# Old window rows copied in eight pieces, and second-half token operands made behind the fifth product

## The edit

The copy of the window rows becomes eight transfers, one for each sample, issued when units 3, 5, ... 17 begin. The constants and the small pooling-memory copy are issued ahead of them, without the wait for unit 3. The tables place the second-half operands at the end of a unit's fifth product (sums 8 and 9 in units 3 and 4, splits 7 to 10 in units 5 to 8, splits 11 to 13 at unit 13 and just behind it; sum 11 stays where it was). Both engines make the weights that are due before the token operands of the same step, and the first unit's operands move back by one step.

```diff
--- before.py
+++ after.py
@@ -144,12 +144,14 @@
         k = self.k
         for dst, src in ((k.ident, "c_ident"), (k.mean_w, "c_mean"), (k.lnp, "ln")):
             eng.dma_start(dst[:], k.d[src]).then_inc(self.consts, 16)
-        eng.dma_start(k.d["win_s_old"], k.d["win"][:, DEC_SEQ:WINDOW]).then_inc(self.copied, 16)
         eng.dma_start(k.d["c_s_old"], k.d["c_old"]).then_inc(self.copied, 16)
+
+    def copy_rows(self, eng, b):
+        eng.dma_start(self.k.d["win_s_old"][b], self.k.d["win"][b, DEC_SEQ:WINDOW]).then_inc(self.copied, 16)
 
     def finish_rest(self, eng):
         eng.wait_ge(self.consts, 48)
-        eng.wait_ge(self.copied, 32)
+        eng.wait_ge(self.copied, 16 * (DEC_BATCH + 1))
 
 
 class Split:
@@ -478,8 +480,9 @@
             dve.tensor_tensor(out=x_low_of(x), in0=x_source(x), in1=x_high_of(x).bitcast(F32), op=ALU.subtract).then_inc(x_split, 1)
 
 
-        sum_spot = {8: 39, 9: 46, 11: x_freed[0] + 1, 13: x_freed[2] + 3}
-        spot = {7: 50, 8: 57, 9: 64, 10: 71, 11: x_freed[0] + 2, 12: x_freed[0] + 3, 13: x_freed[0] + 5}
+        quiet = lambda u: product_at[u, 4] + 1
+        sum_spot = {8: quiet(3), 9: quiet(4), 11: x_freed[0] + 1, 13: quiet(PAIRS) + 3}
+        spot = {7: quiet(5), 8: quiet(6), 9: quiet(7), 10: quiet(8), 11: quiet(PAIRS), 12: quiet(PAIRS) + 2, 13: quiet(PAIRS) + 4}
         at_spot = lambda table, n: [x for x in table if table[x] == n]
 
         due = lambda n: [g for g in range(len(weights)) if (freed[g - RING] if g >= RING else 0) == n]
@@ -524,8 +527,10 @@
             def _(pool):
                 inputs.wait_x(pool, 0, 1)
                 inputs.fetch_half(pool, 1)
-                pool.wait_ge(product, products.index((3, 0)))
                 inputs.fetch_rest(pool)
+                for b in range(DEC_BATCH):
+                    pool.wait_ge(product, product_at[3 + 2 * b, 0])
+                    inputs.copy_rows(pool, b)
                 inputs.finish_rest(pool)
 
             @block_.tensor
@@ -600,13 +605,15 @@
                                 act.wait_ge(stored[u % 2], 16 * loads_of(u - 2))
                             to = Y[:, u % 2, 1 if not single(u) else 0, 0:QUART]
                             act.activation(to, acc[:, u % 2, A, 0:QUART], ACT.Copy).then_inc(out_last, 1)
-                    if n < 4:
-                        round_x(act, (5, 2, 4, 6)[n])
-                    for x in at_spot(spot, n):
-                        round_x(act, x)
+                    if n == 0:
+                        round_x(act, 5)
                     for g in due(n):
                         if g > 1:
                             round_w(g)
+                    if 2 <= n <= 4:
+                        round_x(act, (2, 4, 6)[n - 2])
+                    for x in at_spot(spot, n):
+                        round_x(act, x)
 
             @block_.vector
             def _(dve):
@@ -664,20 +671,21 @@
                                 dve.wait_ge(stored[u % 2], 16 * loads_of(u - 2))
                             dve.tensor_tensor(out=y[:, 0, QUART:HALF], in0=part[:], in1=b[:, C, 0:QUART], op=ALU.add).then_inc(sum_two, 1)
                     if n == 0:
-                        sum_x(dve, 4)
-                        sum_x(dve, 2)
-                    if n == 3:
+                        rest_x(dve, 5)
+                    for g in due(n):
+                        sum_w(g + 2)
+                        if g > 1:
+                            rest_w(g)
+                    if n in (1, 2):
+                        sum_x(dve, (4, 2)[n - 1])
+                    if n == 4:
                         sum_x(dve, 6)
-                    if n < 4:
-                        rest_x(dve, (5, 2, 4, 6)[n])
+                    if 2 <= n <= 4:
+                        rest_x(dve, (2, 4, 6)[n - 2])
                     for x in at_spot(sum_spot, n):
                         sum_x(dve, x)
                     for x in at_spot(spot, n):
                         rest_x(dve, x)
-                    for g in due(n):
-                        if g > 1:
-                            rest_w(g)
-                        sum_w(g + 2)
 
 
 def rope(nc, k, name, proj, tiles, kept, outputs, prefetch, tables, load_tables):
```

## What the kernel has to compute

```python
# even layer; h: tokens x 1024, w_in: 27 tiles of 128 columns (the last one padded)
q, qr, kvc, kvs, kvw, gate, hg = _even_split(h @ w_in, pos, lb)
# the samples' window memory, an output
keys = jnp.concatenate([win_buf, kvw.astype(win_buf.dtype)], axis=1)
return o, keys[:, -WIN_BUF:]
```

## Where the time went without the edit

| what | value |
|---|---|
| time, median of 3 | 3303.69 us (3301.99 to 3310.05) |
| profiled execution, its own time | 3308.58 us |
| its span in the trace | 3306.5 us |
| PE busy, whole span | 2971.7 us (90%) |
| DVE busy, ACT busy, whole span | 1788.7 us (54%), 958.2 us (29%) |
| copy of the window rows | one transfer, 4064.0 KB, issued at 47.6 us |
| weight loads of the projection | 54 of 512.0 KB, median 4.4 us from issue to landing |

### Its profile

How to read it: one execution, slowest core, us unless ns; L and a number is a source line. 1 busy time by engine, 2 the same in 40 slices (tenths; PEclk the granted TensorE clock), 3 DMA queues, 4 the chain that set the end, 5 groups by cost and what they waited for, 6 DMA issues and landing times. The chain is left out here.

```text
span 3306.5 us, 50053 instructions
## 1 busy us (share of the span) xinstructions
PE 2971.7 (90%) x19939; PEld 2684.1 (81%) x19939; DVE 1788.7 (54%) x3359; ACT 958.2 (29%) x1778; POOL 316.6 (10%) x274
## 2 busy tenths in 40 slices
PE   6999899978799999999997875678799999999996
PEld 6999466547799999999996853645599999999995
DVE  6886388747465433443446339977365343433445
ACT  4554166632433000000003216745332000000003
POOL 0000200005000000000000623744000000000000
PEclk9999889995799999999998987879799999999998
DMA  5444310022211111111100411300211111111101
GB/s 220 154 171 152 120 52 1 1 80 98 71 61 52 39 64 38 38 43 45 46 31 0 136 61 53 112 36 27 71 45 43 61 39 39 41 50 39 64 14 53
DMA packets 81610, 211.82 MB, mean 64 GB/s; under 512 B 13080, under 2 KB 43960, under 8 KB 72628
## 3 DMA queue, kind: packets, MB, share of 16 engines
q1 hardware_dynamic: 78100, 196.39, 17.3%
q0 software_dynamic: 1824, 9.38, 0.9%
q10 hardware_dynamic: 1488, 3.24, 0.3%
HBM read 177.97 MB, written 35.36 MB: 65 GB/s over the span
## 5 line engine op out<-in xcount | busy, mean ns | idle before, releaser
L174 PE MATMUL f_up<-f_x_high,f_w_first 128*128 128x352 f32 (+2 forms) x1056 | 347.7, 329 | 13.7 <-issue 13.7
L176 PE MATMUL f_up<-f_x_high,f_w_first 128*128 128x352 f32 (+2 forms) x1056 | 344.6, 326 | 0.0
L174 PE MATMUL f_up<-f_x_high,f_w_second 128*128 128x352 f32 (+2 forms) x1056 | 344.4, 326 | 0.0
L176 PE MATMUL f_up<-f_x_high,f_w_second 128*128 128x352 f32 (+2 forms) x1056 | 342.5, 324 | 0.0
L175 PE MATMUL f_up<-f_x_low,f_w_first 128*128 128x352 f32 (+2 forms) x1056 | 342.4, 324 | 0.0
L175 PE MATMUL f_up<-f_x_low,f_w_second 128*128 128x352 f32 (+2 forms) x1056 | 340.3, 322 | 0.0
L1220 DVE TENSOR_TENSOR f_gated<-f_silu,f_up 128x352 f32<-128x352 f32 x108 | 56.3, 521 | 506.0 <-PE f_up L176 506.0
L174 PE MATMUL f_down<-f_h_high,f_w_high 128*128 128x352 f32 (+2 forms) x960 | 313.4, 326 | 15.5 <-issue 7.3
L175 PE MATMUL f_down<-f_h_low,f_w_high 128*128 128x352 f32 (+2 forms) x960 | 309.8, 323 | 0.0
L176 PE MATMUL f_down<-f_h_high,f_w_low 128*128 128x352 f32 (+2 forms) x960 | 309.5, 322 | 0.0
L1234 DVE TENSOR_TENSOR xT_sb<-xT_sb,f_down 128x352 f32<-128x352 f32 x384 | 198.5, 520 | 160.8 <-PE f_down L176 160.8
(11 more groups left out here) (540 smaller groups left out, 6595.8 us busy)
## 6 DMA issues: line engine op xcount, KB each, us to landing
f_raw<-w SPq DMA_DIRECT2D x44, 1024.0 KB, 4.8
pe_raw<-w_in_e SPq DMA_DIRECT2D x54, 512.0 KB, 4.4
f_raw__2<-w SPq DMA_DIRECT2D x22, 1024.0 KB
pe<-pe_y SPq DMA_DIRECT2D x54, 264.0 KB, 2.4
odd_oT<-w_in_o SPq DMA_DIRECT2D x18, 512.0 KB, 4.0
po<-po_y SPq DMA_DIRECT2D x8, 528.0 KB, 2.9
pages_kv<-cache_cmp SPq DMA_DIRECT2D x32, 128.0 KB, 3.4
pages_kv<-cache_slc SPq DMA_DIRECT2D x32, 128.0 KB, 2.1
```

Source lines behind the costliest of these rows:

```text
L174: pe.matmul(out, wh, xh, start=n == 0, stop=False)
L176: return pe.matmul(out, wl, xh, start=False, stop=n == depth - 1)
```

## Expected

The prediction took TensorE to set the pace in the even input projection. The copy's stop, 13.4 us, plus smaller stops, 7.4 us, made 20.8, of which 20 were taken: 3303.7 - 20 = 3284 us, range 3275 to 3295.

## Timing with the edit

Faster: a run takes 0.73% less time than it did.

| | before | after |
|---|---|---|
| time, median of 4 runs each | 3304.91 us (3301.99 to 3310.05) | 3280.92 us (3278.60 to 3284.46) |
| ratio after to before | | 0.9927 (95% interval 0.9909 to 0.9944) |
| profiled execution: own time, span | 3308.58, 3306.5 us | 3278.60, 3276.0 us |
| last output sum of the projection on DVE | 323.00 us | 301.42 us |
| span behind that sum | 2983.5 us | 2974.6 us |

The medians differ by 24.0 us. The projection, the only stage that the change touches, ends 21.6 us earlier.

What follows compares the result with a forecast made beforehand.

Steps and rivals of the forecast that it cites:

- The copy holds up a weight load: Projection, 60 to 80 us: TensorE loses 13.4 us behind a late weight load; with eight spaced pieces this stop goes whole.
- the forecast's strongest rival: Each of eight copy pieces makes a weight load miss its use by 3.3 us, costing 26 us, ending near 3309 us.
- The four stops of about 1.2 us: Projection, wherever a second-half operand was made: TensorE stops, 4.7 us together, go when operand work follows the fifth product.
- The 2.7 us at the change of halves: TensorE's stop near the projection's change of halves: 2.7 us counted as gained, though operand work there should keep about 1 us.
- perhaps 1 gained by the clock: Projection: perhaps one us more than the 7.4 us of the smaller stops, for the clock that dipped.
- The new order in the first unit: First unit of the projection: the changed order of work was counted as nothing either way.
- 83 matmuls in ten microseconds: Even input projection: TensorE's undisturbed pace at full granted clock, used to turn 55 matmuls into 6.6 us.
- 20.8 us forecast: Sum of gains in the projection: 13.4 us for the copy's stop plus 7.4 us for the smaller stops; 20 taken.

## Afterwards

### Why the prediction came out near, and which of its steps missed

The kernel got 24.0 us faster, from 3304.9 to 3280.9 us, ratio 0.9927 (0.9909 to 0.9944). **The main cause is the copy of the window rows**: with the eight spaced transfers alone in the kernel before, the projection ended 13.8 us earlier (309.17 in place of 323.00 us) and the median fell from 3300.5 to 3287.4 us. The projection is computed in 28 units, most of about 10 us, at the pace of TensorE. Forecast were 3284 us, within 3275 to 3295.

*The copy holds up a weight load, 13.4 us, which goes whole when the copy is cut into eight transfers two units apart.* Right, and so was its size: 13.5 us by the two units around it. A 512 KB weight load took 10.5 us from issue to landing, as a median from 44 to 80 us, with the single transfer:

```profile
pe_raw<-w_in_e SPq DMA_DIRECT2D x4, 512.0 KB, 10.5
```

The median hides the load that counted, issued at about 52 us and landed at about 74, with VectorE waiting from 62.1 us on:

```profile
pe_raw<-w_in_e SPq DMA_DIRECT2D x1, 512.0 KB, 21.8
```

With the spaced transfers the median was 4.0 us in the same stretch, and from 30 to 150 us TensorE waited for nothing, so the forecast's strongest rival, a load missed with every piece for 26 us in all, did not come:

```profile
pe_raw<-w_in_e SPq DMA_DIRECT2D x8, 512.0 KB, 4.0
```

The wait carried the name of a VectorE sum, but VectorE itself stood behind the load. The forecast let the copy run from 47.6 to 74.0 us; its packets ran from 49.2 to 71.4, and 74.0 is when the load landed.

The argument, cutting into eighths two units apart, was only part of the reason. The single transfer kept no more than 48.6% of the DMA engines busy from 52 to 62 us, against all of them (101.0% by the same count) when the same bytes went in one transfer with an outer dimension of 16. That one transfer, unspaced, left a stop of 5.0 us in place of 13.5. The outer dimension before was 8, the samples. The Trainium skill, page "DMA: Bandwidth & Descriptors", section "Why a DMA increments its semaphore by 16 and not by 1", says that a transfer is laid on the largest number of engines, up to 16, that divides the slowest dimension of its source and of its destination; by it 8 samples give 8 engines. The share of 48.6% agrees. I did not ask, ahead of the result, on how many engines the transfer lay. That the pieces, of one sample each, lay on all of them (issued together they kept 90.8% busy in the same stretch) was luck, and what the spacing would have won with pieces on half of the engines is not shown.

*The four stops of about 1.2 us go.* Right: 5.0 us came from these four units. With the old places of the operands put back alone each lost 0.77 us again, so the places are worth about 3.1 us of the five, and the rest came with the new order of VectorE's work, which the forecast did not count there.

*The 2.7 us at the change of halves go, with about 1 us of operand work left and perhaps 1 gained by the clock.* Wrong. The change of halves is where the units of the second half of the tokens begin. TensorE's waits there are 1.5 + 1.2 us, as much as before; only 0.8 us were won. Three operand splits and two operand sums, about 1.25 us each, still stand within 15 us on a VectorE that was nearly full (9.35 of 10 us from 160 to 170). Moved a few products on, they hold up other work. ScalarE stood for 1.98 us before it could round one operand, because VectorE was just making its sum (`main_oT`), and the result copy that TensorE waited 1.5 us for (`pe_two`) came behind that rounding:

```profile
166.25 1.08 ACT L476 ACTIVATE pe_x_more<-main_oT 128x1056 fp32r<-128x1056 f32 x1 [1.98 <-DVE main_oT L466]
167.24 0.37 ACT L579 ACTIVATE pe_two<-pe_acc 128x264 f32<-128x264 f32 x1
```

*The new order in the first unit counts for nothing.* Wrong: it costs. The second unit's operands come later, TensorE's wait in the first units grew from 4.4 to 6.2 us, and with their old steps put back alone the projection ended 3.3 us earlier, in the one execution that was profiled (298.13 in place of 301.42).

*A term that the sum did not have.* The forecast took 83 matmuls in ten microseconds as undisturbed; the kernel after does 85. In the loop over due weights (those whose place in the ring has just come free) the weight sum moved ahead of the weight remainder, two swapped lines in the diff. VectorE now makes the sum while ScalarE rounds. With the two lines swapped back alone, undisturbed units took 10.37 us in place of 10.17 and the projection ended 4.7 us later. Before, this cost about 0.2 us at one product of every unit, too little for any list of waits; only the period of the units shows it.

So 20.8 us forecast and 21.6 found in the projection agree better than their terms do, and that is luck: the shorter units brought 4.0 us that the sum did not have, while the start took 1.75 (the 3.3 us, less about 1.2 that the swap won there) and the change of halves kept about 2. The 24.0 us are the difference of two medians, and their other 2.4 us are not traced to anything. The stretch behind the projection ran from 2965.9 to 2983.5 us in eight profiled executions of kernels that do the same there, so no part of the change has to explain them.

### What to carry to other kernels

A bulk copy with nobody waiting for it is not free: look at what was issued next to it and when that landed, and at the share of the engines that its own queue keeps busy while it runs. If that share hangs at a half, try an outer dimension of 16, then space the pieces out; here the first was worth about 8.5 us and the second 5. Where two engines take turns in a loop, put what needs neither's answer into the wait, and compare the period of undisturbed turns as well as the waits, since a fifth of a microsecond in every turn is in no list. Work that was moved by a few products within a nearly full engine, at the change of halves, changed who waits and won 0.8 us.

### What the runs showed of the hardware

One transfer of 4064 KB with an outer dimension of 8 kept 48.6% of the 16 DMA engines busy from 52 to 62 us, and 22.2 us passed from its first packet to its last. With an outer dimension of 16 the same count gave 101.0%, and 13.7 us passed; as eight transfers of 508 KB issued together, 90.8% and 16.0 us. Behind the first of these, loads and stores ran on at a share of 0.51 from 72 to 76 us, when the copy was over. One or eight transfers made little difference once all engines were in use: the projection ended at 306.25 and 307.94 us.

After the long stop of the kernel before, in which TensorE stood from about 65 to 77 us, the granted clock was 0.50, its lower level of 1.2 GHz; with the weights in time it stayed at 1.00. With the eight transfers issued together TensorE waited 4.6 us but the two units around lost 7.2: 20 matmuls went in 4 us at 0.51 where 35 go at 1.00, so a stop costs more than its own length.
